# Expert weights: the first matrices of the next but one pair, loaded behind the next pair's second and output matrices

**Profiler page.** One profiled execution on the slowest core, in us unless ns is written; L12 is line 12 of the kernel. 1 busy time (PEld: TensorE's weight loads), 2 busy tenths in 40 slices (PEclk: granted clock), 3 DMA queues, 4 the chain that ended last, 5 costly groups with the idle time before them and its releaser, 6 DMA issues.

```text
span 1604.7 us, 25931 instructions
## 1 busy us (share of the span) xinstructions
PE 1563.2 (97%) x11055; PEld 1264.5 (79%) x11055; DVE 880.6 (55%) x1302; ACT 647.7 (40%) x1024; POOL 58.2 (4%) x28
## 2 busy tenths in 40 slices
PE   9999999889889999999999999999999999999998
PEld 8887434334435349989899899999999999899998
DVE  5944212112121148677877676647576878576653
ACT  2034112202101136464754654435464664554443
POOL 0000000000000000033000000000006000000000
PEclk9999999999999999999999999999999999999999
DMA  9176999999999995636244456474653543365450
GB/s 349 52 314 265 401 426 428 427 428 428 430 428 428 427 405 200 216 123 218 107 157 159 144 172 209 159 264 160 198 177 124 181 158 132 128 211 179 166 211 27
DMA packets 130954, 393.91 MB, mean 245 GB/s; under 512 B 4769, under 2 KB 60449, under 8 KB 118049
## 3 DMA queue, kind: packets, MB, share of 16 engines
q1 hardware_dynamic: 130848, 392.39, 65.0%
HBM read 386.34 MB, written 1.05 MB: 241 GB/s over the span
## 4 chain that ended last, share of the span: by engine, by line
PE 81%; DMA 9%; DVE 7%; ACT 1%; issue 1%; SPq 0%; DVEq 0%; ACTq 0%
PE psum L1358 11%; PE psum L1078 11%; PE psum L1079 11%; PE psum L1086 11%; DMA ring<-w 8%; PE psum L1445 4%; DVE outs L2141 3%; PE psum L1750 2%; PE psum L1751 2%; PE psum L1748 2%; PE psum L1601 2%; PE psum L1320 2%; PE psum L1038 1%; PE psum L1546 1%; PE psum L1547 1%; PE psum L1545 1%
## 5 line engine op out<-in xcount | busy, mean ns | idle before, releaser
L1078 PE MATMUL psum<-h_parts,w_hi 128*128 128x256 f32 x1472 | 364.5, 286 | 0.1
L1079 PE MATMUL psum<-h_parts,w_lo 128*128 128x256 f32 x1472 | 355.0, 279 | 0.0
L663 DVE TENSOR_TENSOR w_lo<-raw_a,w_hi 128x1024 fp32r<-128x1024 f32 x186 | 225.1, 1222 | 113.5 <-ACT w_hi L1770 112.6
L1078 PEld LDWEIGHTS psum<-h_parts,w_hi 128*128 128x128 f32 x1472 | 276.3, 188 | 12.3 <-issue 9.2
L1079 PEld LDWEIGHTS psum<-h_parts,w_lo 128*128 128x128 f32 x1472 | 277.4, 188 | 0.2
L1770 ACT ACTIVATE w_hi<-raw_a 128x1024 fp32r<-128x1024 f32 x202 | 210.8, 1055 | 160.8 <-PE psum L1086 64.9
L1086 PE MATMUL psum<-h_parts,w_hi 128*128 128x256 f32 x1472 | 201.8, 279 | 0.0
L1358 PE MATMUL psum<-ring,outs 128*64 128x512 f32 x704 | 165.3, 616 | 21.6 <-DMA ring<-w 21.6
L1086 PEld LDWEIGHTS psum<-h_parts,w_hi 128*128 128x128 f32 x1472 | 184.6, 188 | 0.0
L1358 PEld LDWEIGHTS psum<-ring,outs 128*64 128x64 f32 x704 | 56.6, 142 | 122.8 <-issue 122.8
L663 DVE TENSOR_TENSOR w_lo<-raw_b,w_hi 128x1024 fp32r<-128x1024 f32 x92 | 111.4, 1221 | 53.0 <-ACT w_hi L1770 52.6
(11 more groups left out here) (318 smaller groups left out, 2541.6 us busy)
## 6 DMA issues: line engine op xcount, KB each, us to landing
ring<-w SPq DMA_DIRECT2D x66, 2048.0 KB, 16.5
raw_a<-w_in SPq DMA_DIRECT2D x20, 2048.0 KB, 8.2
raw_a<-w_gu SPq DMA_DIRECT2D x32, 1024.0 KB, 7.6
raw_b<-w_in SPq DMA_DIRECT2D x10, 2048.0 KB, 8.0
ring<-w SPq DMA_DIRECT2D x16, 1024.0 KB, 15.4
wp<-w SPq DMA_DIRECT2D x7, 2048.0 KB, 18.4
hs<-w SPq DMA_DIRECT2D x7, 2048.0 KB, 22.7
raw_b<-w_gu SPq DMA_DIRECT2D x12, 1024.0 KB, 6.7
```

Source lines behind the costliest of these rows:

```text
L663: return eng.tensor_tensor(chunk_part(w_lo, n), chunk_raw(n), chunk_part(w_hi, n).bitcast(F32), ALU.subtract)
L1078: mm(to, hi[:, k, :], h_hi[:, k, :], start=(k == 0), stop=False)
L1079: mm(to, lo[:, k, :], h_hi[:, k, :], start=False, stop=False)
```

**Timings so far.**

| what | us |
|---|---|
| median of 3 runs (lowest, highest) | 1606.4 (1604.5, 1610.61) |
| the profiled execution, its own time | 1606.77 |
| its span in the profile | 1604.7 |
| TensorE busy | 1563.2 (97% of the span) |
| VectorE busy | 880.6 (55%) |
| ScalarE busy | 647.7 (40%) |
| queue of the loads, 392.39 MB | 65.0% of 16 DMA engines |
| chain that ended last: TensorE, DMA, VectorE | 81%, 9%, 7% |
| granted TensorE clock, mean | 0.99 |

**Task.**

```python
D_MODEL, SEQ, N_EXPERTS, D_EXPERT = 1024, 256, 32, 512     # float32

def hierarchical_moe(h, ..., w1, w3, w2):
    t = h.reshape(bsz * s, d)                      # 256 tokens
    ...                                            # combine: two experts of one group for each token
    out = jnp.zeros_like(t)
    for e in range(N_EXPERTS):
        act = jax.nn.silu(t @ w1[e]) * (t @ w3[e]) # w1, w3: 1024 x 512
        out = out + combine[:, e:e + 1] * (act @ w2[e])   # w2: 512 x 1024
    return out.reshape(bsz, s, d)

def reference(...):
    x = first_block(...)      # x + mixer, x + hierarchical_moe, rmsnorm
    return second_block(x, ...)   # 2 layers: w_in projections, three attentions, gates, cross attention, SwiGLU
```

**Patch.** In `pair_after`, which issues the loads that follow on one another, the wait for the first products and the loads of the first matrices move behind the other two kinds. The conditions of the waits and the places are the same.

```diff
                 def pair_after(i, odd):
                     n = first + i * 2 + (2 - odd)
-                    sp.wait_ge(w1_done, n + 1)
-                    load_w1(i * 2 + (3 - odd), 1 - odd)
                     sp.wait_ge(w3_done, n + 1)
                     load_w3(i * 2 + (2 - odd))
                     sp.wait_ge(w2_done, n + 1)
                     load_w2(i * 2 + (2 - odd))
+                    sp.wait_ge(w1_done, n + 1)
+                    load_w1(i * 2 + (3 - odd), 1 - odd)
```

**Predicted.** Transfers near 428 GB/s were taken to set the expert loop's pace. The tail's +34.6 us, +3 for slow products and -3 to -4 for the next weights gave 1640 us, 8 times in 10 between 1628 and 1649.

**After the run.** The kernel now needs 2.9% more time.

The changed kernel took 1652.95 us (median of 4 runs, 1649.33 to 1654.45) against 1606.16 us before (4 runs, 1604.5 to 1610.61): 46.8 us more, a ratio of 1.0287 with a 95% interval of 1.0272 to 1.0301. The profiled execution of the changed kernel took 1649.33 us, the fastest of its four, so the two profiles lie only 42.6 us apart in their spans (1604.7 and 1647.3).

A forecast was written before the change was run, and what follows sets the result against it.

The forecast's parts named there:

- the tail decides: Unrolled end, pairs 14 and 15: their late first matrices make the last output product end at 627 instead of 592.5, +34.6 us.
- the steady loop costs nothing: Expert loop past its beginning: every buffer is free in time, since TensorE needs about 7 us per product.
- The gap where the loop begins: At pair 3's second matrices: their transfer can move up from 342.4 to 332.6 us, leaving at most about 1 us.
- the reading of the row: Loop's beginning: pair 2's second product ends just before 331.79 us, freeing space for pair 3's second matrices, landed 20.32 us later.
- The stretch from the end of pair 13's second product to the start of pair 15's first: Tail: from 553.5 us, pair 14's second, output and pair 15's first matrices are issued, landing at 565, 575.5 and 585.5.
- The low clock after the waits: Tail, twice on the path: a product after a wait takes 8.53 to 8.80 us instead of 7.04, +3 us.
- The next block's first weights have landed by then, -3 to -4: Start of the block behind the expert pairs: its first weights are no longer waited for, a gain of 3 to 4 us.
- The queue's turn: Tail: pair 14's second matrices can be issued only after pair 13's second product; the stream stands about 16 us, start-up included.
- The strongest way to no loss: Tail: earlier arrivals in the loop leave a lead covering the later landings of the two early products; stream ends at 1,605 us.

**Why the prediction was too low.**

Main cause of the measured outcome. The new order puts the first matrices of pairs 14 and 15 behind the second and output matrices of the pair ahead, and TensorE's unrolled end wants exactly those two earlier: it computes pair 14's first product before pair 13's second, and pair 15's before pair 14's second. With the change in these two steps alone the kernel took 1647.55 us, 42.0 more than before; with these two steps put back and the change in all others it took 1613.44, 7.9 more. The full change cost 46.8. The loads stood in their turn, from 541 to 558 us, because pair 14's second matrices need the place that pair 13's second product frees, and that product stood behind the one that waited.

Right: that the tail decides, and by this mechanism. The prediction said that pair 14's first product would wait for its matrices, that the transfers would stand meanwhile because pair 13's second product frees the place of pair 14's second matrices, and that pair 15's first product would then wait as well. The trace shows TensorE idle for 20.25 and 24.97 us and the transfers at 0 GB/s from 545 to 555 us. Also right: the steady loop costs nothing, 428 to 429 GB/s with either order.

Wrong: 1640 us with a range up to 1649, 1652.95 measured. The terms that were off, in the order of their place in the kernel; the first two are the steps that failed:

- The gap where the loop begins was put at "at most about 1 us". It was 6.5 us in the changed kernel (the traffic missing between 208 and 228 us), and the change in the loop without the tail cost 7.9 us. The step that failed is the reading of the row: the transfer that starts at 331.79 us and was taken for pair 3's second matrices is pair 7's. The expert pairs begin with a product at 149.98 us, not at about 220, and the loads of the loop at 209.28 us, not near 330. In the kernel before, pair 2's first and second product, the first loads of the loop, and pair 6's first and second product are (timelines of TensorE and of SyncE's queue)

```profile
202.03 13.91 PE L1358 MATMUL psum<-ring,outs 128*64 128x512 f32 x64
...
209.28 17.83 SPq L783 DMA_DIRECT2D ring<-w  x6
...
317.16 13.91 PE L1358 MATMUL psum<-ring,outs 128*64 128x512 f32 x64
```

  At the true place TensorE is farther behind the transfers, because pairs 0 to 2 are loaded ahead of it: in the changed kernel pair 2's second product ended at 213.4 us, when the stream had been dry for some 4 us. Even at pair 7, where the row did belong, the gap was 3.9 us: with the change setting in there the kernel took 4.2 us more.
- The stretch from the end of pair 13's second product to the start of pair 15's first was put at 32.0 us (553.5 to 585.5): three transfers of 9.8 us and 2.6 us for the start-up of the stream. It was 35.3 us (557.71 to 593.04), 5.9 more than the 29.4 of the transfers. Behind the issue at 557.74 us some 1.7 us of traffic are missing: none shows before 558.5, and 558 to 561 has 229 GB/s. Another 1.5 us are missing from 568 to 574 us (319 GB/s). There pair 14's output matrices come on, which could only be issued when pair 13's output product had ended, at 568.07 us, just as the transfer ahead of them ran out. Where the other 2.7 us are stays open.
- The low clock after the waits was priced at 3 us and measured 3.7: 64 matmuls in 15.69 and 15.78 us instead of 13.9. The mechanism is right, and the size is 0.7 us off.
- "The next block's first weights have landed by then, -3 to -4" was a gain that hardly came. From the end of the last output product to the end of the kernel it was 1012.1 us before and 1011.5 after. The wait for these weights was ScalarE's and took 1.07 us. The first two rows are of the kernel before, the last two of the changed one:

```profile
594.37 1.06 ACT L1770 ACTIVATE w_hi<-raw_a 128x1024 fp32r<-128x1024 f32 x1 [1.07 <-DMA raw_a<-w_in]
595.98 0.75 PE L1131 MATMUL psum<-h_parts,w_hi 128*128 128x256 f32 x2 [0.62 <-ACT h_parts L1767]
```

```profile
638.66 0.75 PE L1131 MATMUL psum<-h_parts,w_hi 128*128 128x256 f32 x2
...
653.58 0.36 PE L1078 MATMUL psum<-h_parts,w_hi 128*128 128x256 f32 x1 [1.17 <-DVE w_lo L663]
```

  In the changed kernel that wait is gone, and TensorE's first product there starts 2.8 us behind the last output product instead of 3.4. It even gets 2.0 us ahead 14 to 16 us into the block (649.45 against 608.13 us, each less the end of the last output product), but a new wait of 1.17 us for VectorE's part of the weights takes most of that back.

The last output product was forecast to end 34.6 + 3 = 37.6 us later and ended 43.3 later by the two profiles. The profiled execution of the kernel before was late: pair 2's first product, which starts ahead of anything that the new order can act on, began at 202.03 us there, at 199.53 in the changed kernel and at 199.1 to 199.8 in the five kernels of the experiments. With these 2.5 us the 43.3 become 45.8, close to the 46.8 of the medians. Of the 8.2 us between 37.6 and 45.8 the gap where the loop begins has 5.0: pair 14's first product was forecast for 539.5 us and began at 542.03, in an execution 2.5 us ahead. The queue's turn has 3.3. The gain that hardly came adds some 3 us more.

The strongest way to no loss, that a lead gained in the loop would cover the late landings, did not happen. There is a lead, but a small one: pair 13's first product began at 514.7 us instead of 520.5, 5.8 us ahead, of which 2.5 us are the difference of the two executions. The other 3.3 are one transfer of 9.8 us gained less the gap of 6.5. The landing of pair 14's first matrices does not depend on this lead, and the wait of 20.25 us behind it took more than all of it.

One forecast made on the way fell too. Each of the two late steps alone was expected to leave the other's transfer to fill the stand, so that the two single losses would sum to about 37 us, against 47 for both. Pair 14's first matrices late alone cost 14.3 us and pair 15's alone 26.3, together 40.6, and both at once 42.0. The tail before had no wait of TensorE in it, so each new wait counts in full.

Added up, the parts are 42.0 and 7.9 us, 3 us more than the 46.8 measured for the full change. The traces account for that. The kernel with the change in the last two steps only goes over to the new order at pair 13's second matrices, and lacks 3.0 us of traffic there (500 to 524 us); the full change goes over only at the loop's head and has 424 GB/s from 500 to 520 us. Without that hole the parts are 39.0 and 7.9 us, together 46.9. No run tests this by itself, and the intervals of the ratios, about 3 us on each part, would cover the difference too.

**What to carry to other kernels.**

The order of a load queue has to follow the order in which the consumer takes the data, and that order is often another in a peeled or unrolled end than in the loop. Check the last iterations of both programs against each other before a load is moved. A stream that is full in the steady loop can still lose where its order changes, here 6.5, 3.9 and 3.0 us at pairs 3, 7 and 13: a place moved up in the queue is worth nothing until the consumer has freed its buffer, and the test for that is the consumer's row at the very iteration where the order changes, not some iterations later. Where the engine has no idle time in a stage, as TensorE in this tail, each new wait there is paid in full, with a slow start of the product behind it on top.

**What the runs showed of the hardware.**

During the long waits the granted TensorE clock fell to 0.50, the lower level of 1.2 GHz, from 530 to 545 and from 575 to 595 us of the changed kernel. The 64 matmuls behind each wait paid 1.8 and 1.9 us (15.69 and 15.78 us instead of 13.91). The Trainium skill, page "TensorE: Matmul & The Clock Gate", section "What's actually happening", has the idle state at half clock, with work releasing it. By that the trace agrees: 0.50 in both waits, and 1.00 again from 550 and from 600 us. Short waits are less regular. In the changed loop one of 2.70 us left the product behind it at full speed and one of 2.66 us did not, and nothing in these rows tells the two apart (timeline of TensorE, changed kernel):

```profile
287.64 7.09 PE L1358 MATMUL psum<-ring,outs 128*64 128x512 f32 x32 [2.70 <-DMA ring<-w]
...
463.78 8.69 PE L1358 MATMUL psum<-ring,outs 128*64 128x512 f32 x32 [2.66 <-DMA ring<-w]
```

The end of a stream is not sharp. Windows of 1 us of the changed kernel at the landing of pair 14's first matrices:

```profile
538.00:539.00 1.00, 0.00 (x0) 0.00 (x0) 0.00 (x0) 0.00 (x0) 0.00 (x0) 0.50 0.85 360
539.00:540.00 1.00, 0.00 (x0) 0.00 (x0) 0.00 (x0) 0.00 (x0) 0.00 (x0) 0.50 0.46 197
540.00:541.00 1.00, 0.00 (x0) 0.00 (x0) 0.00 (x0) 0.00 (x0) 0.00 (x0) 0.50 0.27 115
541.00:542.00 1.00, 0.00 (x0) 0.00 (x0) 0.00 (x0) 0.00 (x0) 0.00 (x0) 0.50 0.00 0
```

The rate falls to 197 and then to 115 GB/s, and the mean busy share of the 16 DMA engines falls with it (0.46, 0.27); that some of them are through before the others would explain both, but the windows do not show single engines. One more microsecond passes until the product starts at 542.03 us. From 538 to 542 us 2.4 us of traffic are missing. In a full stream the next transfer runs in this time; with nothing queued behind, it is lost to the stream. The Trainium skill, page "DMA: Bandwidth & Descriptors", section "Anatomy of one DMA — SWDGE (gpsimd) path", puts a fixed cost of about 2.0 us on each transfer of that other path, most of it in the completion. Here, on SyncE's queue, the trace shows one microsecond between the last traffic and the product.
